# The residual enters the output's banks by TensorE's transposing form instead of a plain fp32 product with the identity

**Trace summary.** The page is one execution under the profiler, slowest core; times in us unless marked ns, Lnnn a source line. Parts: engine busy times, 40 slices in busy tenths (PEclk is TensorE's granted clock), DMA queues, the critical chain, the costliest instruction groups (busy, mean ns, idle before and its releaser), DMA issues.

```text
span 467.4 us, 7267 instructions; the slowest of 8 cores (463.7 to 467.4 us)
## 1 busy us (share of the span) xinstructions
PE 451.2 (97%) x2838; PEld 392.5 (84%) x2838; DVE 216.6 (46%) x405; ACT 226.8 (49%) x408; POOL 191.5 (41%) x118
## 2 busy tenths in 40 slices
PE   3899999999999999999999989999999999999997
PEld 2688878787788779778898989999999998788785
DVE  2587454345554466565646344333333221625322
ACT  4573662633425645886327755444444732335600
POOL 0004022312324105687723949988888710011300
DMA  6980463142013033312743745555555599962001
GB/s 151 246 284 9 135 179 137 46 134 91 0 49 133 0 91 97 88 48 68 206 134 92 224 149 186 185 191 183 188 183 182 178 297 335 339 197 89 0 2 45
DMA packets 22602, 65.13 MB, mean 139 GB/s; under 512 B 3244, under 2 KB 7468, under 8 KB 22568
## 3 DMA queue, kind: packets, MB, share of 16 engines
q1 hardware_dynamic: 22568, 64.67, 44.9%
HBM read 62.04 MB, written 0.52 MB: 134 GB/s over the span
## 4 chain that ended last, share of the span: by engine, by line
PE 87%; DMA 4%; DVE 3%; ACT 2%; SPq 1%; issue 1%; DVEq 0%
PE ps L1736 15%; PE ps L1737 14%; PE ps L1738 14%; PE ps L2208 9%; PE ps L2110 8%; PE ps L1764 3%; PE ps L1943 3%; PE ps L1969 3%; PE ps L1794 3%; PE ps L1780 3%; DMA xin<-in_x 2%; PE ps L2193 1%; PE ps L2277 1%; PE ps L1748 1%; DMA weights_in_b<-in_w 1%
## 5 line engine op out<-in xcount | busy, mean ns | idle before, releaser
L490 POOL TENSOR_TENSOR weights_a<-weights_in_a,weights_a 128x1024 fp32r<-128x1024 f32 x46 | 109.6, 2394 | 106.8 <-ACT weights_a L638 106.4
L1737 PE MATMUL ps<-xl,weights_a 128*128 128x258 f32 (+3 forms) x376 | 111.5, 297 | 0.0
L1737 PEld LDWEIGHTS ps<-xl,weights_a 128*128 128x128 f32 x376 | 71.1, 189 | 1.5
L1736 PE MATMUL ps<-xh,weights_a 128*128 128x258 f32 (+3 forms) x216 | 68.7, 318 | 0.0
L1738 PE MATMUL ps<-xh,weights_a 128*128 128x258 f32 (+3 forms) x216 | 66.3, 307 | 0.0
L638 ACT ACTIVATE weights_a<-weights_in_a 128x1024 fp32r<-128x1024 f32 x46 | 48.2, 1055 | 24.4 <-DMA weights_in_a<-in_w 24.4
L1736 PE MATMUL ps<-xl,weights_a 128*128 128x258 f32 (+1 forms) x176 | 49.9, 283 | 1.3 <-DVE xl L1532 1.3
L1738 PE MATMUL ps<-xl,weights_a 128*128 128x258 f32 (+1 forms) x176 | 49.5, 281 | 0.0
L1160 DVE TENSOR_TENSOR split_a<-ps,split_a 128x512 fp32r<-128x512 f32 (+1 forms) x32 | 21.0, 655 | 56.3 <-ACT split_a L657 56.3
L1736 PEld LDWEIGHTS ps<-xh,weights_a 128*128 128x128 f32 x216 | 40.7, 188 | 7.1 <-issue 5.6
L2110 PE MATMUL ps<-weights_a,xh 128*128 128x512 f32 x128 | 35.3, 404 | 9.7 <-ACT weights_a L769 7.3
(11 more groups left out here) (279 smaller groups left out, 951.6 us busy)
## 6 DMA issues: line engine op xcount, KB each, us to landing
weights_in_a<-in_w SPq DMA_DIRECT2D x70, 512.0 KB, 4.0
weights_in_b<-in_w SPq DMA_DIRECT2D x20, 512.0 KB, 3.7
weights_in_c<-in_w SPq DMA_DIRECT2D x8, 512.0 KB, 9.4
xin<-in_x SPq DMA_DIRECT2D x7, 512.0 KB, 11.7
vback<-vtok SPq DMA_DIRECT2D x4, 448.0 KB, 3.5
weights_in_a<-in_w SPq DMA_DIRECT2D x12, 128.0 KB, 8.1
xs<-in_x SPq DMA_DIRECT2D x1, 1032.0 KB, 11.5
weights_in_e<-in_w SPq DMA_DIRECT2D x2, 512.0 KB, 13.0
```

Of the source, the lines that this page charges most:

```text
L490: pool.tensor_tensor(wlo[s][:, :, :], wraw[s][:, :, :], whf[s][:, :, :], ALU.subtract).then_inc(sig(f"w_lo{s}"), 1)
L1736: pe.matmul(dst, whi[s][:, k, :], a, start=(n == 0), stop=False)
L1737: pe.matmul(dst, whi[s][:, k, :], z, start=False, stop=False)
```

**Timings so far.**

| what | before |
|---|---|
| time, median of 3 runs (lowest to highest) | 467.52 us (467.05 to 469.23) |
| profiled execution: span of the slowest core, core 4 | 467.4 us |
| spans of the 8 cores | 463.7 to 467.4 us |
| mean granted TensorE clock, by core | 0.999 to 1.000 of full speed |
| TensorE busy | 451.2 us (97% of the span) |
| VectorE, ScalarE, GpSimd busy | 216.6, 226.8, 191.5 us |

**Computes.**

```python
# second_block, last layer
x = x + swa_sink_mixer(x, ln_b, w_in_b, q_norm, sinks, w_out_b, k_band, v_band, cos, sin)
# swa_sink_mixer, its end: o is the attention output, z the gate's projection
return (o * jax.nn.silu(z)) @ w_out
```

**Modification.**

`residual` keeps its place, its operands and its banks. The two products of each call get the argument `is_transpose=True`, the form that `pe.transpose` also issues elsewhere in this kernel.

```diff
@@ -2282,7 +2282,7 @@
                 open_bank(f"f{n}")
                 for d in range(2):
                     pe.matmul(bank(f"f{n}", slice(P * d, P * d + P)), xs[:, 2 * n + d, W - OWN:], ident, start=(d == 0),
-                              stop=False, skip_group_check=True)
+                              stop=False, is_transpose=True, skip_group_check=True)
```

**After the run.** The edit hardly moved the run time (-0.26%).

| what | before | after |
|---|---|---|
| time, median of 16 runs each | 467.66 us | 466.45 us |
| ratio after to before, 95% interval | | 0.9974 (0.9963 to 0.9986) |
| profiled execution: span of the slowest core | 467.4 us | 463.9 us |
| instructions on that core | 7267 | 7251 |
| TensorE busy | 451.2 us | 449.7 us |

The ratio is 0.26% of 467.66 us, that is 1.22 us, with an interval from 0.14% to 0.37%, or 0.65 to 1.73 us. The time is within 0.5% of before, and faster. One of the 16 runs before, at 488.32 us, fell into a slower state of the chip; the ratio leaves it out, and without it the median before is 467.52 us, 1.07 us above that of after.

The account below looks back on a forecast made before the run. The prediction took TensorE to bound the kernel in this stage: the residual falls from 1.79 us to about 0.87 us, 0.92 us less with no new wait, giving 466.6 us, range 465.6 to 467.9 us.

Parts of the forecast that it names:

- TensorE bounds this stretch: From 425 us until VectorE copies the last bank, the chain of waits was said to run through TensorE alone.
- what the residual loses is lost by the end: Residual between last band turn and output projection: its saving, 0.92 us, arrives whole if nothing behind then has to wait.
- a pass costs nearly the same in either form: Residual on TensorE: one pass lasts 272 or 275 ns in the two forms, so only the number of passes changes.
- the price could be read from the band turn's transposes just ahead: Band turn's 8 transposes of 128x128 take 0.87 us, so the residual's 8 passes should take about 0.87 us.
- no new wait surfaces: Projection loop behind the residual: starting at about 446.5 us, it meets no wait; last gate and step both come 0.9 us earlier.
- The way named to the other side: First product accumulating onto each of four transposed banks waits 0.275 us for transposes to drain: 1.1 us cost, time 467.7 us.

**Why the prediction was right.**

Measured were 466.45 us against 467.66 us, a ratio of 0.9974 (0.9963 to 0.9986). The forecast was 466.6 us, a gain of 0.92 us, with a range from 465.6 to 467.9 us.

The main cause is that the residual needs half as many passes on TensorE (a pass is one TensorE instruction in the trace), on the stretch that sets the end. Plain fp32 products with the identity took 16 passes and 1.79 us in the chain of waits; in transposing form they take 8 passes and 0.87 us. From the end of the last band turn to the end of the last copy the kernel needs 18.58 to 18.59 us in place of 19.49 to 19.50 us on the eight cores. These 0.92 us lie within the 0.65 to 1.73 us that the ratio's interval gives.

- That TensorE bounds this stretch, and that what the residual loses is lost by the end: with the residual issued eight times the kernel took 480.46 us, 12.8 us more, where seven further rounds of 1.79 us make 12.5 us. The same with the transposes took 472.38 us, 5.9 us above the 466.45 us of one round, where seven rounds of 0.87 us make 6.1 us. Time put into this stretch arrives whole, in both forms: from the end of the band turn to the end of the last copy it became 12.5 and 6.1 us longer.
- That a pass costs nearly the same in either form and only their number changes: in the eightfold rounds a pass takes 14.29 / 128 = 0.112 us in the plain form and 6.99 / 64 = 0.109 us in the transposing one. Sixty-four plain products of the identity in fp32r, one pass each, in the same place took 7.10 us, 0.111 us each. So at 128 columns it isn't the transposing form that makes a pass cheap. At 256 columns, in the kernel before, four fp32r passes take 0.168 us each and 16 plain fp32 passes 0.216 us each, so the equality belongs to this shape.
- That the price could be read from the band turn's transposes just ahead (0.87 us for 8 of the same shape): the residual's 8 took 0.87 us.
- That no new wait surfaces: the projection follows the residual without a gap and its first 16 instructions take 3.46 us, as before. The last gate (VectorE's product that makes the last chunks of `y2`) was done at 455.32 us, and the projection's last step, which needs it, began at about 457.9 us (454.42 us and half of the 6.92 us that the last 32 instructions take).
- The way named to the other side, a drain of the transposes before the first product that accumulates onto them, at 1.1 us for four banks: it didn't occur. The projection's products start at 444.08 us, right when the residual's row ends.

The Trainium skill, on its page "Perfetto Trace Analysis", in the section "Optimizing Tensor Performance" under "Transposes", says to use a transpose rather than a standard matmul for a logical transpose, and that transposes have logic that skips the arithmetic. The trace agrees with the advice (1.79 to 0.87 us). What shortens it here is one pass in place of two: a single-pass plain product of the same shape costs 0.111 us and the transpose 0.109 us. Whether skipped arithmetic is why one pass is enough, no run here shows. Its page "TensorE: Matmul & The Clock Gate", section "Terms", gives the transposing mode as 4 times faster for fp32; measured here against plain fp32 products with the identity, it is 1.79 / 0.87 = 2.06 times, and the measurement decides.

The step that whatever the residual loses is lost by the end, as long as nothing behind it then has to wait, has a limit that this change did not reach. With the residual left out altogether the kernel took 466.05 us, and the stretch was 18.07 us: removing the last 0.87 us gave only 18.58 - 18.07 = 0.51 us. The projection then began 0.12 us late and its first 16 instructions took 3.69 us in place of 3.46 us, so 0.35 us had been hidden behind the residual's passes. Its first weight load, which began 0.27 us ahead of the end of the transposing residual, now began 0.10 us behind the end of the band turn; what held it the profile does not show.

What stays open is the rest of the measured difference: 1.21 us between the medians against 0.92 us in the stretch. The interval holds both, and the traces show no further difference at this place; ahead of the residual the cores scatter by up to 3.9 us (441.75 to 445.63 us at the end of the band's turn in one execution), in code that the change leaves alone. So the medians alone would not show that the gain is the residual's; the stretch on the eight cores does.

**What to carry to other kernels.**

Where an fp32 product with an identity only moves data, count its passes in the trace: where one product shows two instructions, as here, the transposing form can halve the row, also when later products accumulate onto the result in the same bank. Price it by a transpose of the same shape in the same profile, and check in the chain of waits that TensorE runs without a gap up to the end. When the gain is smaller than the spread of the runs, compare a fixed stretch on every core, multiply the part in question eightfold to see its price, and leave it out as well: what added work costs and what removed work gives back were not the same here.

**What the runs showed that was not expected.**

- Over 7 us in which TensorE did nothing but transposes, entered at full clock, its granted clock stayed at full speed, the upper of its two levels (2.4 GHz). The table by stretch of the eightfold transposing kernel (core 6): us, then busy time and instructions of PE, PEld, DVE, ACT and POOL, then granted clock, DMA share and GB/s:

```profile
435.00:444.00 9.00, 9.00 (x49) 6.79 (x48) 3.90 (x10) 5.69 (x15) 2.39 (x2) 1.00 0.00 0
444.00:451.00 7.00, 7.00 (x66) 7.00 (x65) 0.69 (x1) 0.28 (x1) 0.00 (x0) 1.00 0.01 4
451.00:470.00 19.00, 17.27 (x73) 13.35 (x71) 3.39 (x8) 0.00 (x0) 0.00 (x0) 1.00 0.08 27
```

- A weight load is recorded with a median of 141 to 142 ns in transposing form and 192 ns in the plain one, yet the rows advance by 0.109 and 0.112 us per pass. The 50 ns between the loads show in the pace as 3 ns at most; what sets the pace, no run here shows.
- Leaving out work that costs 0.87 us between two rows of products gave back only 0.51 us, as the start of the second row had been hidden behind it.
